# The sixteen memory units dealt out between the branch and output-projection units of a decoder layer

### What does this kernel compute?

```python
u = rms_norm(x, norm_mix)
q, k, v, qi, ki, wi, s_in, g_a, g_b = jnp.split(u @ w_in, offsets, axis=-1)
y_a = sparse_attention(q, k, v, qi, ki, wi * idx_w_scale, rel_bias)   # 8 heads, top-128 keys of each query
y_b = s5_branch(s_in, ..., w_glu, b_glu)     # complex scan, gelu g, then g * sigmoid(g @ w_glu + b_glu)
z = sigmoid(g_a) * (y_a @ w_branch_a) + sigmoid(g_b) * (y_b @ w_branch_b)
x = x + z @ w_out
mem_n = rms_norm(mem, norm_mem)              # 256 memory tokens
k, v = jnp.split(mem_n @ w_cross_kv, 2, axis=-1)      # the "memory units"
x = x + cross_attention(rms_norm(x, norm_cross), k, v, w_cross_q, w_cross_o)
x = x + conv_ffn(rms_norm(x, norm_ffn), w_up, conv_w, conv_b, w_down)    # D_FF 5632
return rms_norm(x, norm_final)
```

### What was edited?

The stream no longer holds the sixteen `m` units in a row. Four stay behind `gb`; four more stand behind each second `wa` unit, two behind `glu`, two behind each second `wb` unit, one before `wo`, and three behind each second of the first six `wo` units. In the order of loading each `m` unit is moved 2.5 places ahead of its place in the order of use, and `m` units use the ring's seven places alone. The late and S5 places are open to wide units from fixed positions on. The memory's sums lie in banks 3, 2, 1 and 6 until the last `m` unit, so bank 6 leaves the side banks meanwhile; `wa`, `wb` and `wo` share banks 0, 4 and 5, and `glu` takes bank 7. The attention's jobs move into the `gb` units, and VectorE's and ScalarE's work on the memory (squares, splits) is put in another order. The same products are computed.

```diff
 
+M_FIRST, M_LAST = 4, 3
 STREAM = [("s", SPLIT)] * (KD // 2)
 for _ in range(KD // 2):
     STREAM += [("keys", 2 * KEYS), ("q", WIDE), ("q", WIDE)]
 for _ in range(KD // 2):
     STREAM += [("values", 2 * KVH * P), ("ga", WIDE), ("ga", WIDE)]
-STREAM += ([("gb", WIDE)] * KD + [("m", SPLIT)] * KD
-           + [("wa", WIDE)] * HEADS + [("glu", WIDE)] + [("wb", WIDE)] * SB + [("wo", WIDE)] * KD
+STREAM += [("gb", WIDE)] * KD + [("m", SPLIT)] * M_FIRST
+for _ in range(HEADS // 2):
+    STREAM += [("wa", WIDE)] * 2 + [("m", SPLIT)]
+STREAM += [("glu", WIDE)] + [("m", SPLIT)] * 2 + ([("wb", WIDE)] * 2 + [("m", SPLIT)]) * (SB // 2) + [("m", SPLIT)]
+for _ in range(M_LAST):
+    STREAM += [("wo", WIDE)] * 2 + [("m", SPLIT)]
+STREAM += ([("wo", WIDE)] * (KD - 2 * M_LAST)
...
 
 
 def open_slots(u):
 
-    name = STREAM[u][0]
-    if u < AT["m"]:
-        return range(RING + 1 if u >= END["values"] + RING else RING)
-    if name == "m":
-        return range(MEM_RING)
-    x_slot = [X_SLOT] if u < AT["up"] + KD else []
-    if u < END["m"] + AHEAD:
-        return list(range(MEM_RING, RING)) + x_slot
-    return list(range(FIRST_S5, SLOTS)) + list(range(RING)) + x_slot
-
-
-
-AHEAD = RING + 1 - MEM_RING
-
-SLOT, USE, BEFORE, _last = [], [], [], {}
-for _u in range(len(STREAM)):
+    ring = list(range(RING))
+    if u < END["gb"]:
+        return ring + [X_SLOT] if u >= END["values"] + RING else ring
+    if STREAM[u][0] == "m":
+        return ring
+    late = list(range(FIRST_LATE, FIRST_MEM)) if u >= AT["wa"] + RING + 1 else []
+    s5 = list(range(FIRST_S5, FIRST_LATE)) if u >= AT["glu"] + RING + 1 + LATE_SLOTS else []
+    mem = list(range(FIRST_MEM, SLOTS)) if u >= END["m"] + FIRST_MEM else []
+    return late + s5 + mem + ring + ([X_SLOT] if u < AT["up"] + KD else [])
+
+
+M_AHEAD = 2.5
+ORDER = sorted(range(len(STREAM)), key=lambda u: u - M_AHEAD if STREAM[u][0] == "m" else u)
+SLOT, USE, BEFORE, _last = {}, {}, {}, {}
+for _u in ORDER:
     _slot = min(open_slots(_u), key=lambda s: _last.get(s, -1))
-    SLOT.append(_slot)
-    USE.append(SLOT.count(_slot))
-    BEFORE.append(_last.get(_slot))
+    SLOT[_u] = _slot
+    USE[_u] = list(SLOT.values()).count(_slot)
+    BEFORE[_u] = _last.get(_slot)
     _last[_slot] = _u
-_early = list(range(AT["m"], AT["m"] + MEM_RING)) + list(range(END["m"], END["m"] + AHEAD))
-LOADS = list(range(RING, AT["m"])) + sorted(_early, key=lambda u: BEFORE[u])
-LOADS += [u for u in range(RING, len(STREAM)) if u not in LOADS]
+LOADS = ORDER[RING:]
...
         gb_bank = [bank[0], bank[4], bank[5]]
-        mk_bank, mv_bank = [bank[3], bank[2]], [bank[1], bank[0]]
-        wa_bank, glu_bank, wb_bank = [bank[4], bank[5], bank[3]], bank[2], [bank[1], bank[0], bank[2]]
+        mk_bank, mv_bank = [bank[3], bank[2]], [bank[1], bank[6]]
+        wa_bank, wb_bank, wo_bank = [bank[0], bank[4], bank[5]], [bank[0], bank[4], bank[5]], [bank[0], bank[4], bank[5]]
+        glu_bank = bank[7]
 
         sems = {}
 
...
 
+            places = [0, 1]
+            filled_so_far = [0, 0]
+
             def fill(name):
-                n = fills[name] = len(fills)
-                if n >= 2:
-                    pe.wait_ge(sem(f"side_read{n % 2}"), n // 2)
-                return bank[6 + n % 2]
+
+                b = places.pop(0)
+                places.append(b)
+                n = filled_so_far[b]
+                filled_so_far[b] += 1
+                fills[name] = (b, n)
+                if n:
+                    pe.wait_ge(sem(f"side_read{b}"), n)
+                return bank[6 + b]
 
             def ended(ins, name):
-                ins.then_inc(sem(f"side_done{fills[name] % 2}"), 1)
+                ins.then_inc(sem(f"side_done{fills[name][0]}"), 1)
...
             gb_jobs = {1: [spread_mask(0), spread_mask(1)], 2: [spread_mask(2)], 3: [turn_values, logits(0)], 4: [logits(1)],
-                       6: [turn_prob(0), logits(2)], 8: [turn_prob(1), weigh(0)], 9: [logits(3)], 10: [turn_prob(2), weigh(1)],
-                       11: [s5_out(1)], 12: [s5_drive(2)], 13: [logits(4)], 14: [turn_prob(3)], 15: [weigh(2)]}
+                       5: [turn_prob(0), logits(2)], 6: [turn_prob(1), weigh(0)], 7: [logits(3)], 8: [turn_prob(2), weigh(1)],
+                       9: [logits(4)], 10: [turn_prob(3), weigh(2)], 11: [s5_out(1), s5_drive(2)], 12: [logits(5)],
+                       13: [turn_prob(4), weigh(3)], 14: [turn_prob(5)], 15: [weigh(4)]}
             for k in range(KD):
                 feature_unit("gb", k, window_at, gb_bank, gb_ready)
                 for job in gb_jobs.get(k, ()):
                     job()
 
-
-            jobs = {0: [logits(5)], 1: [turn_prob(4)], 2: [weigh(3)], 4: [turn_prob(5)], 6: [weigh(4)], 8: [weigh(5)],
-                    9: [s5_out(2)], 10: [s5_drive(3)], 20: [s5_out(3)], 28: [mem_norms]}
-            for k in range(KD):
-                w = need_parts(AT["m"] + k)
+            def memory_unit(k):
+
+                w = need_parts(UNITS["m"][k])
                 pe.wait_ge(sem("mem_lo_done"), k // QUARTER + 1)
                 part_ = [mem_parts[:, k // QUARTER % 3, n, k % QUARTER, :] for n in range(2)]
                 for h in range(XH):
@@ -680,40 +698,57 @@
                         pe.wait_ge(sem("gate_a_done"), h // 2 + 1)
                     three(memory_keys(h), [a[:, h * P:(h + 1) * P] for a in w], part_, k == 0 and h % 2 == 0,
                           k == KD - 1 and h % 2 == 1)
-                for job in jobs.get(2 * k, ()):
-                    job()
                 for t in range(MT):
-                    if k == 0:
-                        pe.wait_ge(sem(("gate_a_done", "gate_b_done")[t]), (len(PARTS), 1)[t])
+                    if k == 0 and t == 0:
+                        pe.wait_ge(sem("gate_a_done"), len(PARTS))
+                    if k == 0 and t == 1:
+                        pe.wait_ge(sem("side_read0"), filled_so_far[0])
+                        places.remove(0)
                     ins = three(mv_bank[t][:, :], [a[:, t * P:(t + 1) * P] for a in part_],
                                 [a[:, XH * P:2 * XH * P] for a in w], k == 0, k == KD - 1)
                 ins.then_inc(sem("units_done"), 1)
-                for job in jobs.get(2 * k + 1, ()):
-                    job()
+
+            memory_unit(0)
+            weigh(5)()
+            memory_unit(1)
+            s5_out(2)()
+            memory_unit(2)
+            s5_drive_half(3, 0)
+            memory_unit(3)
+            s5_drive_half(3, 1)
 
 
             def wa_ready(j):
                 pe.wait_ge(sem("gate_b_done"), len(PARTS))
                 pe.wait_ge(sem("heads_turned"), KVH * SETS)
-                if j == 2:
-                    pe.wait_ge(sem("mem_keys"), 2)
 
             for k in range(HEADS):
                 feature_unit("wa", k, lambda i: ya[:, i, :], wa_bank, wa_ready)
+                if k % 2 == 1:
+                    memory_unit(M_FIRST + k // 2)
+                if k == 5:
+                    s5_out(3)()
 
             pe.wait_ge(sem("gelu_done"), 1)
-            pe.wait_ge(sem("mem_keys"), XH)
             w = need(AT["glu"])
+            pe.wait_ge(sem("side_read1"), filled_so_far[1])
             for blk in range(SB):
                 for k in range(SB):
                     at = k * SSM + blk * P
                     ins = mm(glu_bank[:, blk * WIN:(blk + 1) * WIN], w[:, at:at + P], gel[:, k, :], k == 0, k == SB - 1)
             ins.then_inc(sem("units_done"), 1)
-
-            pe.wait_ge(sem("glu_done"), 1)
-            pe.wait_ge(sem("mem_values"), MT)
+            memory_unit(8)
+            memory_unit(9)
+
+            def wb_ready(j):
+                pe.wait_ge(sem("glu_done"), 1)
+                pe.wait_ge(sem("a_gated"), len(PARTS))
+
             for k in range(SB):
-                feature_unit("wb", k, lambda i: y[:, i, :], wb_bank)
+                feature_unit("wb", k, lambda i: y[:, i, :], wb_bank, wb_ready)
+                if k % 2 == 1:
+                    memory_unit(10 + k // 2)
+            memory_unit(12)
 
 
             def turned_rows(name, src, sem_name, count):
...
-            run("wo", AT["wo"], KD, 1, T, lambda s, k: sig_b[:, k, START[s]:START[s] + S], right)
+            run("wo", UNITS["wo"], 1, T, lambda s, k: sig_b[:, k, START[s]:START[s] + S], wo_bank,
+                side={1: [lambda: memory_unit(13)], 3: [lambda: memory_unit(14), mem_norms], 5: [lambda: memory_unit(15)]})
...
 
-            run("cq", AT["cq"], 4, 4, P, lambda s, k: act_x[:, s, k, :], left, ready=turned_rows("cross", res, "res_ready", 0),
+            pe.wait_ge(sem("mem_keys"), XH)
+            pe.wait_ge(sem("mem_values"), MT)
+            places.insert(0, 0)
...
                 load(u)
-                if u == AT["m"] + QUARTER + MEM_RING - 1:
+                if u == UNITS["m"][QUARTER - 1] + RING + 1:
+
+                    sp.wait_ge(sem("units_done"), UNITS["m"][QUARTER - 1] + 1)
 
```

(184 more changed lines are left out.)

1 line of the change is left out of this document (removed).

### What does the profiler show before the change?

How to read it: one execution, slowest core, us unless ns; L and a number is a source line. 1 busy time by engine, 2 the same in 40 slices (tenths; PEclk the granted TensorE clock), 3 DMA queues, 4 the chain that set the end, 5 groups by cost and what they waited for, 6 DMA issues and landing times.

```text
span 866.2 us, 19833 instructions; the slowest of 8 cores (856.2 to 866.2 us)
## 1 busy us (share of the span) xinstructions
PE 745.3 (86%) x9052; PEld 419.2 (48%) x9052; DVE 293.2 (34%) x486; ACT 148.4 (17%) x255; POOL 206.9 (24%) x300
## 2 busy tenths in 40 slices
PE   5999999999888989679976999999998987666664
PEld 4878887588677878672263323333222242111111
DVE  6973545677483985010022204030303042000001
ACT  6821212211134452000011101000000000000001
POOL 0986988834113000000000003030303031000000
PEclk9999999999898998978999999999999999999999
DMA  8958778469997646999999999999999999999994
GB/s 249 316 152 235 269 255 303 167 233 322 319 340 237 203 159 210 332 334 339 336 328 339 339 337 331 338 339 334 333 338 334 341 331 339 341 336 331 345 338 173
DMA packets 42116, 257.21 MB, mean 297 GB/s; under 512 B 4816, under 2 KB 4816, under 8 KB 14256
## 3 DMA queue, kind: packets, MB, share of 16 engines
q1 hardware_dynamic: 39888, 250.84, 85.7%
q10 hardware_dynamic: 2144, 5.10, 2.3%
HBM read 254.61 MB, written 1.18 MB: 295 GB/s over the span
## 4 chain that ended last, share of the span: by engine, by line
PE 53%; DMA 28%; POOL 6%; DVE 5%; issue 5%; ACT 2%; SPq 0%; DVEq 0%; ACTq 0%; POOLq 0%
PE bank L374 52%; DMA ring<-wstream 17%; DMA late<-wstream 8%; POOL s_area L1703 5%; DMA s_area<-wstream 4%; PE bank L411 1%; POOL s5p L1703 1%; DVE s_area L1061 1%; DVE s_area L851 1%; DVE ring_parts L886 1%; DVE x_area_parts L1138 1%; DVE score L1130 0%; ACT ring_parts L1421 0%; ACT x_area_parts L1421 0%; DVE late L851 0%
## 5 line engine op out<-in xcount | busy, mean ns | idle before, releaser
L1703 POOL TENSOR_TENSOR relu<-queries,par 128x1024 f32<-128x1024 f32 (+1 forms) x6 | 16.2, 2705 | 415.4 <-DVE queries L861 415.4
L1703 POOL TENSOR_TENSOR s_area<-s_area 128x512 f32<-128x512 f32 (+9 forms) x106 | 95.9, 905 | 37.8 <-ACT s_area L1421 30.0
L374 PE MATMUL bank<-ring,acc 128*32 128x512 f32 (+1 forms) x1056 | 99.2, 526 | 6.1 <-DMA ring<-wstream 5.5
L374 PE MATMUL bank<-window,ring 128*64 128x66 f32 x2944 | 98.4, 227 | 6.4 <-issue 6.4
L374 PEld LDWEIGHTS bank<-window,ring 128*64 128x64 f32 x2944 | 92.7, 141 | 21.4 <-issue 20.5
L374 PE MATMUL bank<-x_area_parts,ring_parts 128*128 128x256 f32 (+1 forms) x352 | 79.1, 336 | 0.4 <-DVE ring_parts L886 0.4
L374 PE MATMUL bank<-ring_parts,x_area_parts 128*128 128x512 f32 x224 | 68.5, 412 | 10.8 <-DVE late_parts L946 10.8
L374 PE MATMUL bank<-s_area,acc 128*32 128x512 f32 (+1 forms) x648 | 68.7, 577 | 1.8 <-DMA s_area<-wstream 1.8
L374 PEld LDWEIGHTS bank<-ring,acc 128*32 128x32 f32 x1056 | 32.9, 110 | 70.0 <-issue 49.3
L857 DVE TENSOR_TENSOR s_rows<-s_rows,bank 128x512 f32<-128x512 f32 x8 | 5.5, 686 | 177.4 <-PE bank L374 177.3
L886 DVE TENSOR_TENSOR ring_parts<-ring,ring_parts 128x1024 fp32r<-128x1024 f32 (+2 forms) x40 | 45.0, 1130 | 51.0 <-ACT ring_parts L1421 50.6
(11 more groups left out here) (261 smaller groups left out, 912.2 us busy)
## 6 DMA issues: line engine op xcount, KB each, us to landing
ring<-wstream SPq DMA_DIRECT2D x112, 1024.0 KB, 25.0
s_area<-wstream SPq DMA_DIRECT2D x50, 1024.0 KB, 33.8
x_area<-wstream SPq DMA_DIRECT2D x25, 1024.0 KB, 34.0
late<-wstream SPq DMA_DIRECT2D x20, 1024.0 KB, 33.1
ring<-wstream SPq DMA_DIRECT2D x24, 512.0 KB, 6.3
keys_area<-wstream SPq DMA_DIRECT2D x10, 1024.0 KB, 33.3
late<-xt SPq DMA_DIRECT2D x16, 256.0 KB, 15.4
ring<-wstream SPq DMA_DIRECT2D x8, 336.0 KB, 10.9
```

The lines of the kernel that those rows point to most:

```text
L374: return nc.tensor.matmul(out_, lhs, rhs, start=start, stop=stop)
L1703: return nc.gpsimd.tensor_tensor(out_, a, b, op)
```

### How fast was the old version?

| what | value |
|---|---|
| time, median of 3 runs | 866.82 us (865.5 to 868.11) |
| profiled execution: its time, span of its slowest core | 868.06 us, 866.2 us |
| spans of the eight cores | 856.2 to 866.2 us |
| TensorE busy | 745.3 us (86%) |
| VectorE, ScalarE, GpSimd busy | 293.2, 148.4, 206.9 us |
| moved by DMA | 257.21 MB, mean 297 GB/s |
| chain that ended last | PE 53%, DMA 28%, POOL 6%, DVE 5%, issue 5% |
| a 1 MB unit into a ring place | 25.0 us from issue to landing (median of 112) |

### What was predicted before the run?

The prediction took the weight stream to set the kernel's end, standing still around the memory units: 34 us lost, 18 still lost, 16 regained, so 867 - 16 = 851 us, between 842 and 863 us.

### Did it help?

The kernel now needs 1.6% less time.

With the memory units dealt out the kernel takes 852.52 us (median of 4 runs, 851.74 to 855.07) beside 866.4 us before: the ratio is 0.9843, interval 0.9816 to 0.9869, so about 14 us less. The profiled execution took 851.74 us; its slowest core (core 6) spans 849.9 us. In a few executions the cores of one die show a lower granted clock and the time is over 1.5% longer; all times here leave them out.

The account below looks back on a forecast made before the run.

Parts of the forecast that it names:

- The stream sets the end: Last third, 700 to 800 us: DMA engines full at 337 GB/s, TensorE busy 70.43 of 100 us; later stream end, later kernel end.
- Two wide units to one narrow one match the stream to TensorE: Memory units among the branches: a trio brings 2.5 MB, 7.8 us of stream, for 7.0 us of TensorE; both stay busy.
- The stream then runs ahead into the places that come free: Once the attention's and S5 branch's buffers come free, the stream can run ahead of TensorE; no size of its own.
- Only eight places were open during the row: Memory units' stage before the change: only eight places open, each unit bringing 1.6 us of stream for 3.1 us of TensorE.
- 34 us are lost before, 18 stay lost, 16 come back: 260 to 340 us: 34 us of lost stream, 18 still lost as 260 to 300 us frees too little, 16 us regained.
- The new order of VectorE's and ScalarE's work counts as nothing: Memory work on VectorE and ScalarE, dealt out later, frees the attention's chain from the memory's splits; counted as nothing.
- The way to the other side: late splits at several of sixteen places, 2 us each: Memory units before short chains: late splits or gates, 2 us at each place, 32 us, about 880 us; chance of slower 0.09.

### Why was the forecast right, and where it was not?

The forecast was 851 us (842 to 863) from 867; measured were 852.5 us beside 866.4, ratio 0.9843. The main cause of the gain is that the weight stream no longer stands still while sixteen units of 0.5 MB follow one another: the stream's lost time between 200 and 400 us, mean of eight cores, fell from 31.4 to 21.9 us, so 9.5 of the 14 us are found there. "Lost stream" is the length of each stretch times the share in which the DMA engines were not busy. With the sixteen units put back in a row the loss rose to 50.0 us and the kernel took 886.2 us. The time goes with this loss in every run, to within about 4 us, whatever was changed:

| kernel | lost stream, us | ratio to the kernel before |
|---|---|---|
| before | 31.4 | 1 |
| before, executed again | 31.1 | (864.35 us, one run) |
| changed | 21.9 | 0.9843 |
| changed, units in a row again | 50.0 | 1.0218 |
| changed, eight places until the last memory unit | 22.4 | 0.9896 |
| changed, one product of three | 21.1 | 0.9845 |
| changed, no lead in loading | 22.1 | 0.9881 |
| changed, first splits earlier on ScalarE | 17.2 | 0.9805 |

The steps of the forecast:

- *The stream sets the end.* Right. With two of the memory units' three products left out, nearly 30 us of TensorE's work at the full clock, the kernel took 852.5 us, the same as with them. From 340 to 800 us the DMA share is about 1 in both kernels. The rate there, 336 to 340 GB/s with all eight cores loading, can be held against the Trainium skill, "DMA: Bandwidth & Descriptors", section Specifications, which gives about 358 GB/s as the limit that HBM sets for one core; the trace lies 5 to 6% under it.
- *Two wide units to one narrow one match the stream to TensorE.* Right. From 320 to 340 us the share is 1.00 instead of 0.59 (mean of eight cores), and it is 0.99 there too when only eight places are open.
- *The stream then runs ahead into the places that come free.* It does, but it is worth little: with eight places until the last memory unit the kernel took 854.8 us instead of 852.5 (ratio 0.9896 against 0.9843), so 2 to 5 us, and the loss was 22.4 us instead of 21.9. I had counted on it in words, and ahead of the experiment I put it at 10 us; that was wrong.
- *Only eight places were open during the row.* True for its first 49 us. At 328 us, 14 us ahead of the row's end (342 us), the kernel before issued loads into eight more places of the S5 branch and the attention, and that ended its standstill. So the hole was as long as the narrow units and the closed places lasted together.
- *34 us are lost before, 18 stay lost, 16 come back.* This is the step that missed, and the sign of its error is plain: 31.4 were lost (34 was the slowest core alone), 21.9 stayed and 9.5 came back. The estimate of 18 was too kind to the stage of the first four memory units. From 280 to 300 us the loss rose from 8.8 to 11.2 us. TensorE waits 4.88 us there for the first split, whose high part stands on ScalarE behind a copy, squares, high parts, a table load and gate sigmoids, and 2.6 us for a result of VectorE. After these waits its clock is low, so the four units take 15.6 us (mean of the cores) and not 12. With the first two splits moved ahead on ScalarE, 4.7 of the 21.9 us of loss went away, and the kernel took 847.8 us (ratio 0.9805 against 0.9843, intervals overlapping). Leaving out two of three products, at a clock that was lower still, brought the end of these four units forward by only 1.3 us on the mean of the cores.
- *The new order of VectorE's and ScalarE's work counts as nothing.* That was put too simply. With it TensorE waited 4.88 us for the first split, where it had waited 0.5 us at most, and ahead of 300 us the loss grew by 3.5 us. With the units in a row again and that order kept, TensorE waited 15.8 us for splits, and the kernel took 886.2 us, 20 us more than before; late places had a part in that. The order belongs to the new places of the units. Whether these would have gained as much with the old order, no run shows.
- *The way to the other side: late splits at several of sixteen places, 2 us each.* It occurred at one place, the first, with 4.9 us. The fifteen later units had none, on any core.

That the sum still met the time within 2 us is partly luck. About 6.5 us too much were credited to the recovered stream, and a part that stood in no term came in: the stream ran at 339.0 GB/s from 500 to 700 us instead of 336.1, 0.9%, which over 460 us of full stream is 4 us. The kernel before, executed again, ran at 337.2 there. So some of this belongs to single executions and perhaps 0.5%, 2.5 us, to the interleaving; how much to which, and by what mechanism, stays open. No run here separates it.

### What carries over to other kernels?

Where a stream of loads sets the end, ask of each stage how many bytes a freed place brings against the time for which TensorE holds it, and mix the units whose ratio is poor with those whose ratio is good; here the changed kernel kept to eight places during the mixing still brought 9.0 of the 9.5 us of stream and two thirds of the time gained. Then read the mean lost DMA time over all cores, stage by stage: it went with the time of every kernel here, to within about 4 us, while TensorE's busy time did not: with two products left out it was 728 us instead of 748, and the kernel took 852.5 us both times. An order of the side engines' work belongs to one order of the units: the new one kept with the units put back cost 20 us against the kernel before. And an issuing queue that takes its loads in order keeps free places empty behind one that is not: in that run the S5 places were free at 339 us and loaded at 375 us.

### What was not expected of the hardware?

- The granted clock of TensorE was low after waits in the stage of the first memory units: twelve matmuls take 2.93 us right after the wait of 4.88 us and 1.65 us at 351.84 us, and the granted clock from 280 to 300 us is 0.84 (mean of the cores), where the kernel before had 1.00. With two of three products left out it is 0.59, the least of all, with TensorE busy 12.2 of 20 us (mean of the cores). The two levels are 1.2 and 2.4 GHz, and the Trainium skill, "TensorE: Matmul & The Clock Gate", Part 1, has the lower one as the default of an idle array; the trace agrees in that the slow matmuls follow the waits. What it cost is not shown by a run of its own. Of the first four units the second and third take 3.0 us each, the first 4.6 to 5.5 and the fourth 3.0 to 5.1 us, and this is the stage in which the stream waits for places; 3.6 us for the four together (15.6 - 12) is an estimate of the most that it could cost there.
- The rate of a full stream differed between executions of one and the same kernel by 0.3% (336.1 and 337.2 GB/s from 500 to 700 us), on all eight cores alike. Over half a kernel that is 1.5 us, as much as some effects looked for here.
